# An encoder block on eight cores: order and number format of the attention, Fourier and memory parts, and the places that the weight stream may use

**Profile.** How to read it: one execution, slowest core, us unless ns; L and a number is a source line. 1 busy time by engine, 2 the same in 40 slices (tenths; PEclk the granted TensorE clock), 3 DMA queues, 4 the chain that set the end, 5 groups by cost and what they waited for, 6 DMA issues and landing times.

```text
span 609.6 us, 7421 instructions; the slowest of 8 cores (601.9 to 609.6 us)
## 1 busy us (share of the span) xinstructions
PE 569.4 (93%) x3205; PEld 453.9 (74%) x3205; DVE 252.2 (41%) x289; ACT 180.1 (30%) x231; POOL 51.0 (8%) x40
## 2 busy tenths in 40 slices
PE   3999999999999999999999999995999997999666
PEld 2888888888888888888888888675897676666334
DVE  4656354254333225425336534599643223211001
ACT  5545223132112112313115313435534332200100
POOL 0000000000000000000000001098003900000000
PEclk9999999999999999999999999996999998899979
DMA  8953223131433322312123336993718999999992
GB/s 231 322 168 120 88 77 96 53 103 53 103 139 138 125 84 73 134 43 85 45 60 113 139 138 189 328 326 91 274 72 249 354 315 340 337 340 324 342 296 90
DMA packets 18176, 106.60 MB, mean 175 GB/s; under 512 B 2272, under 2 KB 2784, under 8 KB 7776
## 3 DMA queue, kind: packets, MB, share of 16 engines
q1 hardware_dynamic: 17280, 103.36, 52.1%
q10 hardware_dynamic: 864, 2.78, 1.5%
HBM read 105.87 MB, written 0.26 MB: 174 GB/s over the span
## 4 chain that ended last, share of the span: by engine, by line
PE 82%; DMA 11%; DVE 4%; ACT 1%; issue 1%; DVEq 0%; SPq 0%; ACTq 0%
DMA raw<-stream 10%; PE ps_a L356 9%; PE ps_a L358 9%; PE ps_a L357 9%; PE ps_b L1354 9%; PE ps_b L356 6%; PE ps_b L357 6%; PE ps_b L358 6%; PE ps_d L357 4%; PE ps_d L358 4%; PE ps_d L356 4%; PE ps_c L357 4%; PE ps_c L358 4%; PE ps_c L356 4%; DMA h<-xT 1%; DVE head_b L986 1%
## 5 line engine op out<-in xcount | busy, mean ns | idle before, releaser
L855 DVE TENSOR_TENSOR w_lo<-raw,w_hi 128x2048 fp32r<-128x2048 f32 (+4 forms) x51 | 91.8, 1808 | 15.2 <-ACT w_hi L522 15.1
L522 ACT ACTIVATE w_hi<-raw 128x2048 fp32r<-128x2048 f32 (+4 forms) x51 | 76.3, 1503 | 51.9 <-PE ps_d L358 24.5
L356 PE MATMUL ps_a<-x_hi,w_hi 128*128 128x512 f32 x176 | 69.5, 395 | 10.3 <-DVE x_lo L872 10.3
L357 PE MATMUL ps_a<-x_lo,w_hi 128*128 128x512 f32 x176 | 69.0, 392 | 0.0
L358 PE MATMUL ps_a<-x_hi,w_lo 128*128 128x512 f32 x176 | 69.0, 392 | 0.0
L356 PE MATMUL ps_b<-x_hi,w_hi 128*128 128x512 f32 x160 | 62.5, 390 | 0.0
L357 PE MATMUL ps_b<-x_lo,w_hi 128*128 128x512 f32 x160 | 62.3, 389 | 0.0
L358 PE MATMUL ps_b<-x_hi,w_lo 128*128 128x512 f32 x160 | 62.2, 389 | 0.0
L1354 PE MATMUL ps_b<-raw,scaled 128*64 128x256 f32 (+1 forms) x448 | 51.7, 382 | 0.6 <-DMA raw<-stream 0.6
L356 PEld LDWEIGHTS ps_a<-x_hi,w_hi 128*128 128x128 f32 x176 | 33.3, 189 | 17.4 <-issue 10.5
L1354 PEld LDWEIGHTS ps_b<-raw,scaled 128*64 128x64 f32 x448 | 33.2, 139 | 14.2 <-issue 1.7
(11 more groups left out here) (225 smaller groups left out, 912.4 us busy)
## 6 DMA issues: line engine op xcount, KB each, us to landing
raw<-stream SPq DMA_DIRECT2D x79, 1024.0 KB, 17.0
raw<-stream SPq DMA_DIRECT2D x8, 768.0 KB, 5.3
raw<-stream SPq DMA_DIRECT2D x8, 640.0 KB, 4.6
raw<-stream SPq DMA_DIRECT2D x8, 512.0 KB, 25.4
raw<-stream SPq DMA_DIRECT2D x8, 256.0 KB, 7.5
h<-xT SPq DMA_DIRECT2D x4, 512.0 KB, 7.5
...
```

The costliest lines, as they stand in the source:

```text
L356: nc.tensor.matmul(out, a[0], b[0], start=start, stop=False)
L357: nc.tensor.matmul(out, a[0], b[1], start=False, stop=False)
L522: return nc.scalar.activation(out, in_, ACT.Copy, scale=scale)
L855: return nc.vector.tensor_tensor(out, a, b, op)
```

**Starting point.**

- median of 3 runs: 607.09 us (605.94 to 610.1)
- profiled execution: 611.67 us
- its span on the slowest core (5): 609.6 us; the other cores 601.9 to 608.8
- TensorE busy: 569.4 us (93%), 3205 matmul records
- VectorE, ScalarE, GpSimd busy: 252.2, 180.1, 51.0 us
- transfers: 106.60 MB, mean 175 GB/s

**Computes.**

```python
h = h + 0.5 * swiglu(rmsnorm(h, g_ffn1), w1_gate, w1_up, w1_down)      # D_FF = 2816
n = rmsnorm(h, g_mix); p = n @ w_in
q, k, v, f, gate_f, gate_a = split(p)         # 1024, 256, 256, 512, 1024, 1024 columns
y_f = real(fft2(f as 4 groups of 128 channels, over positions and channels)) @ w_fourier_branch
y_a = attention(q, k, v) @ w_attn_branch      # 16 q heads, 4 kv heads, 64 wide;
                                              # q, k RMS-normed per head, axial rotary, softmax
h = h + (sigmoid(gate_f) * y_f + sigmoid(gate_a) * y_a) @ w_out
h = h + cross_attention(rmsnorm(h, g_cross), rmsnorm(mem, g_mem), w_cq, w_ck, w_cv, w_co)
h = h + 0.5 * swiglu(rmsnorm(h, g_ffn2), w2_gate, w2_up, w2_down)
out = rmsnorm(h, g_final)                     # mem: 256 rows x 1024
```

**Change tried.** The first feed-forward part stays as it was, except that the two tables of the rotation are loaded in it (not behind it). Behind it:

- **Fourier positions first.** `h` is turned by TensorE, 8 groups of 4 transposes (`turn_features`), copied by ScalarE and VectorE, and multiplied with the position table, into which the tokens' norm factors are multiplied (`positions`: 2 x 16 float32 matmuls of 128 columns). Only then comes the weight `f` on the own positions (`fourier`: 2 x 4 float32 matmuls of 512 columns). The `f` products on all tokens, their splits and `position_transform` are gone.
- **Raw float32** for the values (`values`: 8 matmuls of 128 columns with 64-wide loads for each round, in the two halves), the channel transform and the memory (`memory_keys`, `memory_values`: 8 matmuls of 256 columns each). The memory is loaded once, from the SP queue, and its norm factor is multiplied in behind the matmuls. No weight behind `v` is split.
- **Rotation on raw heads**, all of it on VectorE (`start_rotation`, `finish_rotation`), the norm factor last (`head_scale`); GpSimd has none of it.
- **`v` behind `q`, contraction outermost** (`v_feature`): four banks at once, so that places under `x` come free as the features are used.
- **The probabilities** are scaled by ScalarE; after the turn ScalarE copies the even tile and VectorE the odd one.
- **Places**: 21 instead of 19, most of them earlier.

```diff
-SLOT, BEFORE = places(RING, {FIRST["gf0"]: 3, FIRST["yf0"]: 1, FIRST["ck0"]: 2, FIRST["out"] + 3: 2,
-                             FIRST["cq"]: 1, FIRST["ffn2_0"] + 13: 4})
+SLOT, BEFORE = places(RING, {FIRST["gf0"]: 3, FIRST["gf0"] + 3: 1, FIRST["yf0"] - 1: 3, FIRST["ya0"] + 1: 1, FIRST["ya1"]: 1,
+                             FIRST["ck0"]: 1, FIRST["cv"]: 2, FIRST["ffn2_1"]: 2, FIRST["ffn2_8"] + 1: 1})
...
         SLOT_FREE = dict(zip(range(RING, len(raw)), (
             ("chunk_used", FIRST["k"]), ("chunk_used", HI_LAST[2] + 1), ("chunk_used", HI_LAST[3] + 1),
-            ("q_lo", 2), ("chunk_used", FIRST["f1"] + 1), ("scores", N_HEADS // 2), ("z_full", 1), ("z_full", 1),
-            ("pv", N_KV), ("chunk_used", FIRST["cv"] + 1), ("chunk_used", FIRST["cv"] + 1),
-            ("chunk_used", HI_LAST[0] + 1), ("chunk_used", HI_LAST[1] + 1))))
+            ("chunk_used", FIRST["k"] + 1), ("v_features", 1),
+            ("v_features", 2), ("v_features", 3), V_USED, ("q_lo", 2), ("zt_full", 2),
+            ("scores", N_HEADS // 2), ("scores", N_HEADS // 2), ("pv", N_KV), ("pv", N_KV),
+            ("chunk_used", FIRST["cv"] + 1))))
...
+            for k in range(D_TILES):
+                if k >= 2:
+                    pool.wait_ge(S["mem_summed"], k)
+                tt((mem_sq if k else mem_sum)[:, :], mem[:, k, :], mem[:, k, :], ALU.mult)\
+                    .then_inc(S["mem_squared" if k else "mem_summed"], 1)
+                if k >= 1:
+                    pool.wait_ge(S["mem_squared"], k)
+                    pool.wait_ge(S["mem_summed"], k)
+                    tt(mem_sum[:, :], mem_sum[:, :], mem_sq[:, :], ALU.add).then_inc(S["mem_summed"], 1)
...
+            act.wait_ge(S["h_own_kept"], 1)
+            act.wait_ge(S["token_factor_out"], 1)
+            head_squares(1)
+            head_root(1)
+            act.wait_ge(S["h_turned"], 2)
+            q_high(q_source, q_hi, (S["roped"], 2), S["q_hi"])
+            turned_high(2)
+            turned_high(3)
+            v_out(0)
+            turned_high(4)
+            act.wait_ge(S["h_turned"], 6)
             k_high(kq[:, 0:2, :], k_both, (S["roped"], 1), S["k_hi"])
...
+            pe.wait_ge(S["taken"], 2)
+            turn_features(2)
+            turn_features(3)
+            turn_features(4)
+            turn_features(5)
+
+            def positions(half):
+
+                if half == 0:
+                    pe.wait_ge(S["dft_scaled"], TOKEN_TILES)
+                    pe.wait_ge(S["h_turned_act"], 4)
+                    pe.wait_ge(S["v_out"], 1)
+                else:
+                    pe.wait_ge(S["zt_out"], 1)
+                    pe.wait_ge(S["h_turned_act"], 6)
+                    pe.wait_ge(S["h_turned_dve"], 2)
+                for d in range(4):
+                    for k in range(TOKEN_TILES):
+                        last = nc.tensor.matmul(zt_bank[:, d * P:(d + 1) * P], h_turned[:, 4 * half + d, k, :], dft[:, k, :],
+                                                start=k == 0, stop=k == TOKEN_TILES - 1)
+                last.then_inc(S["zt_full"], 1)
...
                 for k in range(TOKEN_TILES):
-                    last = product(out, (v_hi[:, k, g, :], v_lo[:, k, g, :]),
-                                   (pt_hi[:, k, :], pt_lo[:, k, :]), k == 0, k == TOKEN_TILES - 1)
+                    for e, rows in enumerate((LOW, HIGH)):
+                        last = nc.tensor.matmul(pv_bank[rows, :], v_rows[:, k, g, :], p_turned[:, k, :, e, :],
+                                                start=k == 0, stop=k == TOKEN_TILES - 1)
...
-            unit(U["gf0"])
-            pe.wait_ge(S["v_lo"], 2)
-            half_by_token("f0", 0, S["f_full"])
-            combine(U["gf0"])
+            positions(0)
+            turn_features(6)
+            turn_features(7)
+            piece(U["gf0"], 0)
             scores(0)
             scores(1)
-            pe.wait_ge(S["v_lo"], 4)
-            half_by_token("f0", 1, S["f_full"])
+            positions(1)
             turn_probs(0)
             turn_probs(1)
...
+            pe.wait_ge(S["mem_summed"], D_TILES)
+            nc.tensor.matmul(mem_bank, ones[:, :], mem_sum[:, :], start=True, stop=True).then_inc(S["mem_stat"], 1)
             unit(U["yf0"], [("a_out", 1, 0)])
```

More of the change, by code:

```diff
@@ L93 @@
 _chunks("v", (D_TILES, COLS))
-for _n in range(2):
-    _block("gf", _n)
-    _chunks(f"f{_n}", (D_TILES, COLS))
-_wide("ga")
+_wide("gf")
+for _tag in ("f0", "f1", "ga0", "ga0_end"):
+    _chunks(_tag, (4, BANK))
+UNITS.append(("ga0", [(FIRST["ga0"], 0, 4), (FIRST["ga0_end"], 4, 4)], D_TILES))
+_block("ga", 1)
 for _n in range(2):
@@ L123 @@
 OF_UNITS = {c for _, pieces, _ in UNITS for c, *_ in pieces}
-SPLIT = [c for c in range(N_CHUNKS) if c not in OF_UNITS]
+SPLIT = [c for c in range(FIRST["v"] + 1) if c not in OF_UNITS]
 NTH_SPLIT = {c: n for n, c in enumerate(SPLIT)}
@@ L1393, in head_stat @@
                 last.then_inc(S["head_stat"], 1)
-            def by_token(c, out, full, tt_):
-                pe.wait_ge(*lo_ready(c))
-                rows = slice(tt_ * P, (tt_ + 1) * P)
-                for k in range(D_TILES):
-                    last = product(out[:, tt_ // 2, (tt_ % 2) * COLS:(tt_ % 2 + 1) * COLS], x_part(k, rows),
-                                   columns(c, k), k == 0, k == D_TILES - 1)
-                if tt_ == 1:
-                    last.then_inc(full, 1)
-                if tt_ == TOKEN_TILES - 1:
-                    last.then_inc(S["chunk_used"], 1)
@@ L1408, in half_by_token, with v_feature @@
-            def half_by_token(tag, half, full):
-                for tt_ in (2 * half, 2 * half + 1):
-                    by_token(FIRST[tag], ps_a, full, tt_)
-            def key_stat():
-                pe.wait_ge(S["n_neg_half"], 2)
-                pe.wait_ge(S["token_factor_out"], 1)
-                pe.wait_ge(S["own_factor_out"], 2)
-                head_stat(0)
-            unit(U["q1"], between=key_stat)
-            pe.wait_ge(S["h_new"], 2 * D_TILES)
+            def v_feature(k):
+                c = FIRST["v"]
+                for tt_ in range(TOKEN_TILES):
+                    last = product(v_banks[tt_], x_part(k, slice(tt_ * P, (tt_ + 1) * P)), columns(c, k), k == 0,
+                                   k == D_TILES - 1)
+                if k == D_TILES - 1:
+                    last.then_inc(S["chunk_used"], 1)
+                elif k % 2:
+                    last.then_inc(S["v_features"], 1)
@@ L1425, in _ @@
+            for k in range(0, 2):
+                v_feature(k)
             combine(U["q1"])
-            by_token(FIRST["v"], ps_a, S["v_full"], 1)
-            pe.wait_ge(S["head_neg_half"], 1)
+            for k in range(2, 4):
+                v_feature(k)
             head_stat(1)
-            half_by_token("v", 1, S["v_full"])
-            pe.wait_ge(S["mem_sum"], 1)
-            nc.tensor.matmul(mem_stat_bank, ones[:, :], mem_sq[:, 0, :], start=True, stop=True).then_inc(S["mem_stat"], 1)
@@ L1434, in position_transform @@
[L1434 to L1441 removed]
+            for k in range(4, D_TILES):
+                v_feature(k)
+            pe.wait_ge(S["taken"], 2)
@@ new lines, in fourier @@
+            def fourier(half):
+                c = FIRST[f"f{half}"]
+                pe.wait_ge(S["zt_out"], 2)
+                pe.wait_ge(S["v_out"], 4)
+                pe.wait_ge(raw_loaded[SLOT[c]], 16 * (USE[c] - (SLOT[c] < 2)))
+                for k in range(4):
+                    last = nc.tensor.matmul(z_bank, z_t[half][:, k, :], raw[SLOT[c]][:, k * BANK:(k + 1) * BANK],
+                                            start=half == 0 and k == 0, stop=half == 1 and k == 3)
+                last.then_inc(S["chunk_used"], 1)
@@ L1451, in channel_transform @@
             def channel_transform():
-                pe.wait_ge(S["z_lo"], 1)
+                pe.wait_ge(S["z_out"], 1)
                 for i in range(2):
-                    s, z = slice(i * P, (i + 1) * P), slice(i * OWN, (i + 1) * OWN)
-                    last = product(a_bank, (ch_hi[:, s], ch_lo[:, s]), (z_hi[:, :, z], z_lo[:, :, z]), i == 0, i == 1)
+                    last = nc.tensor.matmul(a_bank, channel[:, i * P:(i + 1) * P], z_own[:, :, i * OWN:(i + 1) * OWN],
+                                            start=i == 0, stop=i == 1)
                 last.then_inc(S["a_full"], 1)
@@ L1555, in memory_values @@
                 c, rows = FIRST["cv"], slice(m * P, (m + 1) * P)
-                pe.wait_ge(*lo_ready(c))
+                pe.wait_ge(raw_loaded[SLOT[c]], 16 * (USE[c] - (SLOT[c] < 2)))
                 for k in k_range:
-                    last = product(ps_a[:, 1, m * COLS:(m + 1) * COLS], (mem_hi[:, k, rows], mem_lo[:, k, rows]),
-                                   columns(c, k), k == 0, k == D_TILES - 1)
+                    last = nc.tensor.matmul(ps_a[:, 1, m * COLS:(m + 1) * COLS], mem[:, k, rows],
```

(1 more changed line is left out.)

615 lines of the change are left out of this document (278 added, 337 removed).

**Forecast.** Two bounds were taken: TensorE, with one hole, and a late stream at the end. Terms -14.4 + 1.1 - 13.4 = -26.7 took the span from 609.6 to 582.9 us, the median to 580.4; forecast 580, range 570 to 593.

**After the run.** New time over old: 0.9496, so faster.

The changed kernel ran in 576.7 us, the median of 4 runs (576.3 to 579.28), beside 607.8 for the kernel before in the same comparison: a ratio of 0.9496, with a 95% interval of 0.9451 to 0.9540. In a second comparison it had 576.0 us (5 runs) and 0.9471 (0.9447 to 0.9495). The forecast was 580 us, with a range of 570 to 593.

The account below looks back on a forecast made before the run.

Parts of the forecast that it names:

- The hole: TensorE empty from 410.6 to 418.2 us, slow clock to 423.0: 7.5 and 2.1 us go, together -9.6.
- The prices of TensorE: Fourier part: float32 matmuls at 0.24 us for 128 columns (7.7 in all), 0.93 for 512; net -6.7 us.
- Values: Matmuls of the values in two halves: 5.2 us (bounds 3.7 to 7.2) for 5.8 before, net -0.6.
- The new waits: TensorE before yf0: 0.8 us for token factors, 0.8 for turned copies, 0.7 for the copy before the next scores; +2.3.
- The memory: From yf0 to ffn2_0: the 2.68 us wait goes, raw matmuls add 3.5 and two turns 0.3; net +1.1 us.
- Is a chunk late?: End of the stream: last transfer at 564 us, TensorE needs it at about 574; TensorE bounds the end by 10 us.
- The term for the end: From 565.0 to 601.8 us in the kernel before: 23.4 us of work for 36.8, if no chunk is late; -13.4.
- From span to median: Span 582.9 us plus 2.1 gives a profiled execution of 585.0; less 4.6 as before gives a median of 580.4.
- A: Cheaper than the sum: 128-column matmuls hide their loads, values at their lower bound, no new waits; 572 us, chance 0.12.
- B: Heads and softmax rounds late: slow VectorE operations give 590 us, or ScalarE copies delaying every round 588; chance 0.22.
- C: Stream not freed, a late place holding SP's queue: 604 us in full, 592 for half the gain; chance 0.10.
- D: Slower than before: softmax rounds uncovered, TensorE's clock falls to 1.2 GHz each time; 618 us, chance 0.04.

Follow-up runs that it names:

- less_bytes: Changed kernel with a quarter of the columns of 22 to 28 late chunks (ffn2_4 and later) not loaded: 575.78 us.
- less_tensor: Changed kernel with every other feature tile of the memory's keys and values left out, 16 float32 matmuls fewer on TensorE: 575.97 us.

**Why the prediction was right and where it wasn't.**

**The hole: right.** -9.6 forecast; the trace has no wait for VectorE in its place and no clock under 1.00. Its cause, GpSimd's work beside VectorE's, is shown by taking that work away from the kernel before; putting some into the changed kernel lengthened VectorE's operations again, but too early to bring the hole back.

**The prices of TensorE: one right, one mis-sized.** Positions came at 0.23 each, 7.2 us for 7.7. The four float32 matmuls of 512 columns per half took 3.4 and 3.5, 0.87 each for 0.93. The Trainium skill (FP8 and Floating Point Precision, TensorE Precision Notes) has true float32 take four passes; with as many for 128 columns as for 512, a matmul of 128 is a quarter of 0.87, 0.22. The trace agrees, with 0.23. **Values** were mis-sized: four times 0.87 to 1.03 us (the row at 439.68 to the start of the next), 3.8 in all, where I took 5.2; that is near the lower bound of 3.7, which was half of a 256-column matmul: the weight loads added next to nothing.

**The new waits: half of them.** Forecast 2.3; found 0.89 for turned copies (0.8 forecast) and 0.25 for the copy before the next scores (0.7). The 0.8 for the token factors didn't appear on this core, and 0.38 of it on the slowest core of `less_bytes`. VectorE had them out at 388.6, a microsecond before my 389.7. The scores began at 416.8 (418 forecast), with `k_both` ready at 416.3. `yf0` began at 455.6 for 458.8; the prices and the waits named here make up 3.5 us, for these 3.2.

**The memory: the step that failed most.** I forecast that `yf0` to `ffn2_0` grows by 1.1 us; it shrank by 3.1. Four things were missing. The wait of 2.68 us was followed in the kernel before by a slow stretch, just like the big hole, which I had priced there and not here: its clock was 0.77 from 505.4 to 512.0, 1.5 us of full-clock work (first row below). A wait of 0.46 us before a turn went too. And the sum for `ffn2`'s norm, which stood ahead of `ffn2_0` with a wait of 1.29 us, stands behind its first piece now; that is in the order of the changed kernel and I passed over it, 1.1 us. Lastly the 32 raw matmuls took 0.44 us, not 0.47: 1.0. These are 4.1 of the 4.2.

```profile
505.40:512.00 6.60, 6.60 (x41) 6.49 (x42) 1.27 (x3) 0.43 (x2) 0.00 (x0) 0.77 1.03 354
...
521.30:525.10 3.80, 3.80 (x31) 3.35 (x30) 0.00 (x0) 0.00 (x0) 0.00 (x0) 0.60 1.00 338
```

The slow stretch does not follow every such wait. All eight cores of the kernel before have the wait of 2.68 us, and two of them, 4 and 7, show a clock of 1.00 from 500 to 512, where the other six show 0.86.

**Is a chunk late? The answer was wrong.** I had the last landing at 564 (566.1), which is near, but TensorE there at 574, and so TensorE as the bound by 10 us. TensorE was there 8 us earlier, the two met on the core that ends last, and `less_tensor` and `less_bytes` show that neither leaves anything to gain alone. The term for the end, -13.4, came out at -14.0 by errors that nearly cancel: 1.5 us of waits for the stream came in, the 0.97 for the last pair's output didn't show, and the pairs of `ffn2`, which I had left unchanged, took 42.4 us up to their last piece for 43.7. They too had begun in a slow stretch (second row above, a clock of 0.60), behind the wait of 1.29 us. Had TensorE's work come out 7 us cheaper still, the time would not have followed.

**From span to median: two errors that partly cancel.** The sum gave a span of 582.9 and the trace has 574.9: 8.0 us too long, 3.2 before `yf0`, 4.2 up to `ffn2_0`, 0.6 behind. I then took off 4.6 us because the profiled execution of the kernel before stood that far above its median. That of the changed kernel stands 0.3 above its own. The offset belonged to one execution and not to the kernel. So the 580 is closer to 576.7 than its working deserved, and that part is luck.

**The rivals.** *A* (572) was about half true: its values and half of its waits. It could not have come in full, since the stream held the end. *B* fell: VectorE's operations took 0.69 and 1.22. *C* did not happen, but its mechanism is real: with late places the time is 590 to 594, about the half gain of 592 that I had given it, and far from the full 604. *D* fell with *B*: the clock was 1.00 in every stretch of the rounds.
